# Token-wise roots in the opening, a stream loaded in five parts, value products that begin in their second bank, and a layout with 32 places for raw weights

## The chip, the cores and the metric

The kernel runs on 8 NeuronCores of one Trainium2 chip, two dies of four cores. Each core computes 64 of the 512 output tokens and needs the earlier tokens as context; no core talks to another. The time is that of the slowest core, in device microseconds, and the median of several executions is quoted.

## The reference, cut to what matters

```python
h = concatenate([meta, x])                       # 16 + 512 tokens, D_MODEL 1024
for layer in range(2):
    h = h + 0.5 * swiglu(rms_norm(h, g_ffn1[layer]), w_ffn1_in[layer], w_ffn1_out[layer])   # D_FF 2816
    u = rms_norm(h, g_mix[layer])
    if layer == 0:
        h = h + attn_mixer(u, w_attn_in, b_f, w_attn_out)   # 8 stick-breaking + 8 forgetting heads of 64
    else:
        h = h + pool_mixer(u, w_pool, scale)                # trailing means over 2, 4, 8, 16 tokens
    h = h + 0.5 * swiglu(rms_norm(h, g_ffn2[layer]), w_ffn2_in[layer], w_ffn2_out[layer])
return rms_norm(h, g_final)[:, 16:]
# rms_norm(x, g) = x * rsqrt(mean(x * x) + 1e-6) * g ; everything is float32
```

## The kernel before, in words

**Stages.** A core holds the stream `h` turned (channels on 128 partitions, DK = 8 tiles, T = 528 tokens in two halves of HALF = 264). The first feed-forward of layer 0 and the keys and values are computed for all 528 tokens, everything later for the core's own Q = 80 tokens, and the last feed-forward for 64. So the stages are: opening (load `h`, squares, norm), first feed-forward in three blocks of 8, 8 and 6 tiles, keys (K), queries (Q), values with attention (V), output projection (O), two feed-forwards of 66 units each, the pooling mixer, and the last feed-forward.

**The weights.** They come as 300 units of 128x1024 float32 (512 KB each), in the order of use, all issued by SyncE (SP) in its one in-order queue: `fetch(u)` waits until the place of unit u is free and starts its transfer. The places are `raw` (RAW = 7), `freed_raw` (6, free once the first feed-forward's operands are dead), `more_raw` (8, free when the eight V units are used: `wait_ge(unit_done, V_AT + DK)`) and `kv_raw` (9, free pair by pair with `pv_done`). That is 30. A plan at build time gives each unit its place. Units 113 to 120 are the first in `more_raw`; in the layout after the change it is units 115 to 122, by the same plan. Up to the third last stage a weight is split in two float32r parts: ScalarE writes `w_hi` (L982), VectorE the rest `w_lo` (L1288), into a ring of four units, and TensorE takes three products (high by high, high by low, low by high). The pooling mixer and the last feed-forward use the raw float32 places directly (L884, L921, L942), so there a place is free when TensorE has used it.

**The opening.** The eight tiles of `h` come by eight transfers, `x_landed[k]`. ScalarE squares a tile (L996), VectorE adds it to `sumsq` (L1336), `column_sums` (L493) sums over the partitions with a matrix of ones, so that every partition has all 528 sums. ScalarE splits unit 0 (`high_steps(1)`) and takes the roots (L1000), VectorE splits unit 0 (`low_steps(1)`) and takes 128x528 reciprocals into `rinv` (L1341), then `normed(k)` (L1346) scales the tiles. `keep_warm` (L551) is a train of products on constants that nobody reads, 9 before the sums and 6 behind them (each float32 product is two instructions in the records). `plain_products` (L524) then computes units 0 to 3, 192 instructions of 264 columns; the later tiles of a block come by seven products in place of eight (`group`, L587), whose operands VectorE and ScalarE combine. L621 is the second product of a block.

**The value stage.** In each turn i of the loop at L771, TensorE does `values(i)` (24 products into each of the two banks of a pair, L503), `pair_scores(i)` (L711, L717), `turn_values(i)` (five transposes into `psum[0]`, L685) and `turn_probs(i - 1, ...)` (L727). VectorE meanwhile does the masks, the maximum (L1538) and `values_out(i)`: it copies the first bank (L1519, 112x512) and then the second (L1520, 80x128). From the third turn on, `values(i)` begins with a wait for both copies of the turn before:

```python
elif i > 1:
    pe.wait_ge(v_ready, i)
```

GpSimd's queue issues `wf`, `bf_col` and `pad_row` (the forget gate's weights, its bias and the padding) as soon as the constants have landed, and four rows much later.

Of the kernel before, what the change touches and what calls it, by code (L numbers as in the profile page):

```python
# [49 lines left out]
RAW = 7  # L50
# [12 lines left out]
WARM = (9, 6)  # L63
# [124 lines left out]
def trunk(nc, xT, weights, w_fg, b_fg, pad, gains_d, pool_scale, g_final, consts_d, out):  # L188
    ctx = ExitStack()
    with ctx:  # L190
# [11 lines left out]
        consts = sb("consts", [P, C_COLS])  # L202
# [4 lines left out]
        wf = sb("wf", [P, DK * NH])  # L207
        wf_hi = sb("wf_hi", [P, DK * NH], F32R)
        wf_lo = sb("wf_lo", [P, DK * NH], F32R)
        bf_col = sb("bf_col", [NH, 1])  # L210
        pad_row = sb("pad_row", [NH, T])
# [3 lines left out]
        o_hi = sb("o_hi", [P, O_SPLIT, Q], F32R)  # L215
        o_lo = sb("o_lo", [P, O_SPLIT, Q], F32R)
        o_all = sb("o_all", [P, DK, Q])

# [3 lines left out]
        sums.close()  # L222
        fg, fg_l, decay = square[0:NH, 0, :], square[0:NH, 1, :], sumsq[0:NH, :]
# [11 lines left out]
        sb("mixing_gap", [P, T], F32, mixing)  # L235
# [62 lines left out]
        freed_raw = sb("freed_raw", [P, FREED, UNIT])  # L298

# [9 lines left out]
        x_landed = [sem(f"x_landed{k}") for k in range(DK)]  # L309
        consts_landed = sem("consts_landed")  # L310
        gains_landed = sem("gains_landed")
        fg_landed = sem("fg_landed")
# [18 lines left out]
        v_turned, v_ready = sem("v_turned"), sem("v_ready")  # L331
# [39 lines left out]
        def k_of(m):  # L371
            return kv[:, m, 0:T]

# [72 lines left out]
        def _(sp):  # L446
# [15 lines left out]
            for k in range(DK):  # L462
                sp.dma_start(h[:, k, :], xT[:, k, :]).then_inc(x_landed[k], 16)
            for u in range(UNITS):
                fetch(u)
                if u == 4:
                    sp.dma_start(consts[:, :], consts_d).then_inc(consts_landed, 16)
# [6 lines left out]
        def _(pool):  # L474
            nc.gpsimd.memset(ones[:, :], 1.0).then_inc(set_up, 1)
            nc.gpsimd.memset(eps_col[:, :], EPS).then_inc(set_up, 1)
            pool.wait_ge(consts_landed, 16)
            pool.dma_start(wf[:, :], w_fg).then_inc(fg_landed, 16)
            pool.dma_start(bf_col[:, :], b_fg).then_inc(fg_landed, 16)
            pool.dma_start(pad_row[:, :], pad).then_inc(fg_landed, 16)  # L480
# [8 lines left out]
        def _(pe):  # L489
# [39 lines left out]
            def plain_products():  # L529

                for k in range(DK + BEHIND):
# [5 lines left out]
                    if k >= BEHIND:  # L537
                        if k == BEHIND:
                            pe.wait_ge(lo_ready, 2)
                        plain_step(1, 1, k - BEHIND)  # L540
                for u in (2, 3):
# [6 lines left out]
            def keep_warm(n):  # L548

                for _ in range(n):  # L550
                    nc.tensor.matmul(psum[2][:, 0, :], ones[:, :], gate_s[:, 0:512], start=True, stop=True)  # L551
# [46 lines left out]
            column_sums(3)  # L598
# [66 lines left out]
            def values(i):  # L665
# [5 lines left out]
                elif i > 1:  # L671
                    pe.wait_ge(v_ready, i)
                for k in range(DK):
# [291 lines left out]
        def _(act):  # L965
# [99 lines left out]
            for k in range(DK):  # L1065
                act.wait_ge(x_landed[k], 16)
# [747 lines left out]
```

## Time and the profile before

| | us |
|---|---|
| median of 3 executions (848.92 to 849.80) | 849.13 |
| the profiled execution | 852.99 |
| its span on the slowest core (core 1) | 850.4 |
| the other cores' spans | 847.5 to 850.3 |

| engine | busy us | share |
|---|---|---|
| TensorE matmul | 802.6 | 94% |
| VectorE | 561.6 | 66% |
| ScalarE | 434.3 | 51% |

The span runs from the first to the last instruction of a core; the profiled execution's own time is 2.6 us more than it. The shares are means over stages with different limits, so the views below go stage by stage. A "granted clock" of 1.00 is 2.4 GHz for TensorE, 0.50 is 1.2 GHz. The DMA share is the mean busy share of the core's 16 DMA engines.

### The profile page before, as it was taken

The page shows a single profiled execution, that of the slowest core. Times are in us where ns is not written, and L with a number is a line of the kernel's source. Part 1 is how long each engine was busy: PE and PEld are TensorE (multiplying, and loading weights), DVE is VectorE, ACT ScalarE, POOL GpSimd, SP SyncE. Part 2 cuts the span into 40 slices and gives each one's busy share as a digit, 9 for nine tenths or more (in the row PEclk, how much of TensorE's full clock was granted, in tenths as well). Part 3 has the DMA queues.
Part 4 walks back from the last instruction along what each step waited for, and adds up shares of the span by engine and source line. Part 5 has one row for each costly group of instructions (what it writes and reads, how often), then busy time and mean ns, then how long its engine had stood idle before and what let it go on. Part 6 is the DMA issues. An engine that isn't in the chain of part 4 may idle for free.

```text
span 850.4 us, 13696 instructions; the slowest of 8 cores (847.5 to 850.4 us)
## 1 busy us (share of the span) xinstructions
PE 802.6 (94%) x5459; PEld 646.7 (76%) x5459; DVE 561.6 (66%) x788; ACT 434.3 (51%) x703; POOL 4.3 (1%) x13
## 2 busy tenths in 40 slices
PE   8889999999999999999999999999999999987675
PEld 3889999999999999999998888566665666641111
DVE  5989954599853598676447666589998999820001
ACT  4556632366641366544325444588888888710001
POOL 0000000000000000000000000000000000000000
PEclk9899999999999999999999999999999999999999
DMA  8513362133352132672227233999999999999995
GB/s 245 165 51 100 99 172 77 50 100 100 100 163 86 50 94 75 167 236 77 90 86 221 76 100 100 272 328 329 317 337 312 328 337 316 332 319 330 320 336 171
DMA packets 45309, 160.84 MB, mean 189 GB/s; under 512 B 5288, under 2 KB 5544, under 8 KB 45248
## 3 DMA queue, kind: packets, MB, share of 16 engines
q1 hardware_dynamic: 44800, 159.28, 59.8%
q8 instruction: 43, 0.70, 0.3%
q0 software_dynamic: 288, 0.57, 0.2%
q14 instruction: 18, 0.15, 0.1%
q10 hardware_dynamic: 160, 0.13, 0.0%
HBM read 159.70 MB, written 0.26 MB: 188 GB/s over the span
## 4 chain that ended last, share of the span: by engine, by line
PE 79%; DMA 10%; DVE 7%; ACT 2%; issue 1%; SPq 1%; DVEq 0%; ACTq 0%
PE pair L587 23%; PE pair L621 15%; PE pair L816 14%; PE pair L503 11%; PE pair L840 7%; DMA more_raw<-weights 5%; DMA kv_raw<-weights 4%; PE pair L765 2%; DVE w_lo L1288 1%; PE pair L660 1%; PE pair L921 1%; DMA raw<-weights 1%; PE pair L711 1%; ACT w_hi L982 1%; PE pair L741 1%
## 5 line engine op out<-in xcount | busy, mean ns | idle before, releaser
L982 ACT ACTIVATE w_hi<-raw 128x512 fp32r<-128x512 f32 (+2 forms) x215 | 162.0, 768 | 123.0 <-PE pair L621 69.6
L1288 DVE TENSOR_TENSOR w_lo<-raw,w_hi 128x512 fp32r<-128x512 f32 (+2 forms) x215 | 183.6, 864 | 34.2 <-ACT w_hi L982 32.1
L587 PE MATMUL pair<-xs_hi,w_hi 128*128 128x264 f32 x560 | 159.1, 284 | 2.9 <-ACT pair L1038 2.0
L587 PE MATMUL pair<-xs_lo,w_hi 128*128 128x264 f32 x560 | 159.4, 285 | 0.0
L587 PE MATMUL pair<-xs_hi,w_lo 128*128 128x264 f32 x560 | 158.7, 283 | 0.0
L587 PEld LDWEIGHTS pair<-xs_hi,w_hi 128*128 128x128 f32 x560 | 105.4, 188 | 3.5 <-DVE w_lo L1288 2.6
L587 PEld LDWEIGHTS pair<-xs_hi,w_lo 128*128 128x128 f32 x560 | 105.4, 188 | 0.0
L587 PEld LDWEIGHTS pair<-xs_lo,w_hi 128*128 128x128 f32 x560 | 105.2, 188 | 0.0
L621 PE MATMUL pair<-hid_hi,w_hi 128*128 128x264 f32 x352 | 71.7, 285 | 0.0
L621 PE MATMUL pair<-hid_lo,w_hi 128*128 128x264 f32 x352 | 71.5, 285 | 0.0
L621 PE MATMUL pair<-hid_hi,w_lo 128*128 128x264 f32 x352 | 71.2, 283 | 0.0
L503 PE MATMUL pair<-x_hi,w_hi 128*128 128x264 f32 x256 | 53.7, 291 | 4.3 <-DVE kv L1520 3.5
L816 PE MATMUL pair<-w_hi,px_hi 128*80 128x512 f32 x176 | 55.8, 398 | 1.7 <-DVE w_lo L1288 0.6
L621 PEld LDWEIGHTS pair<-hid_lo,w_hi 128*128 128x128 f32 x352 | 54.7, 188 | 0.0
L621 PEld LDWEIGHTS pair<-hid_hi,w_lo 128*128 128x128 f32 x352 | 54.7, 189 | 0.0
L816 PE MATMUL pair<-w_lo,px_hi 128*80 128x512 f32 x176 | 54.6, 391 | 0.0
L1288 DVE TENSOR_TENSOR w_lo<-kv_raw,w_hi 128x1024 fp32r<-128x1024 f32 x41 | 49.8, 1223 | 7.1 <-ACT w_hi L982 5.8
L816 PE MATMUL pair<-w_hi,px_lo 128*80 128x512 f32 x176 | 54.4, 390 | 0.0
L621 PEld LDWEIGHTS pair<-hid_hi,w_hi 128*128 128x128 f32 x352 | 54.4, 189 | 0.0
L1288 DVE TENSOR_TENSOR w_lo<-freed_raw,w_hi 128x1024 fp32r<-128x1024 f32 x39 | 47.5, 1222 | 9.2 <-ACT w_hi L982 7.8
L503 PE MATMUL pair<-x_lo,w_hi 128*128 128x264 f32 x256 | 52.0, 285 | 0.0
L1454 DVE SCALAR_TENSOR_TENSOR h<-pair,h 128x528 f32<-128x528 f32 x24 | 17.0, 708 | 52.9 <-PE pair L621 52.5
(234 smaller groups left out, 1340.2 us busy)
## 6 DMA issues: line engine op xcount, KB each, us to landing
raw<-weights SPq DMA_DIRECT2D x124, 512.0 KB, 5.8
kv_raw<-weights SPq DMA_DIRECT2D x59, 512.0 KB, 19.3
more_raw<-weights SPq DMA_DIRECT2D x55, 512.0 KB, 19.0
freed_raw<-weights SPq DMA_DIRECT2D x54, 512.0 KB, 18.6
raw<-weights SPq DMA_DIRECT2D x8, 384.0 KB, 4.9
h<-xT SPq DMA_DIRECT2D x8, 264.0 KB, 6.8
consts<-constants SPq DMA_DIRECT2D x1, 688.0 KB, 14.2
scale_row<-pool_scale POOLq DMA_DIRECT2D x2, 128.0 KB, 7.2
```

The costliest lines, as they stand in the source:

```text
L503: mm = nc.tensor.matmul(psum[at][:, e, 0:HALF], w[:, blk], a[:, k, e * HALF:(e + 1) * HALF], start=(k == 0 and w is whi and a is x_hi), st ...
L587: mm = nc.tensor.matmul(to, w[:, blk], a[:, j, k, :], start=j < 2 and k == i == 0, stop=k == DK // 2 - 1 and i == 2, skip_group_check=True)
L621: mm = nc.tensor.matmul(psum[m % 4][:, e, 0:HALF], w[:, blk], a[:, l, e * HALF:(e + 1) * HALF], start=(l == 0 and w is whi and a is hid_hi ...
L660: mm = nc.tensor.matmul(psum[2][0:Q, e, :], a[:, k, 0:Q], w[:, e * 512:(e + 1) * 512], start=(k == 0 and a is x_hi and w is whi), stop=(k ...
L711: mm = nc.tensor.matmul(scores(h)[:, e, :], q_t[rows, m, :], kv[rows, m, at], start=True, stop=h == 0, skip_group_check=True)
L741: mm = nc.tensor.matmul(head_out(m)[rows, :], v_of(m)[0:kn, j, rows], p_turn[m % 2][0:kn, j, e * Q:(e + 1) * Q], start=j == 0, stop=j == N ...
L765: mm = nc.tensor.matmul(psum[0][0:Q, e, :], a, w[:, at], start=m == i == 0, stop=m == DK - 1)
L816: mm = nc.tensor.matmul(psum[1][0:n, c % 2, :], a[:, k, 0:n], w[:, at], start=(k == 0 and a is px_hi and w is whi), stop=(k == DK - 1 and ...
L840: mm = nc.tensor.matmul(psum[0][0:n, e, :], a[:, c % 2, t, 0:n], w[:, at], start=(begin and a is ph_hi and w is whi), stop=(end and w is wlo))
L982: nc.scalar.activation(ring_of(step)[0][:, 0:source.shape[-1]], source, ACT.Copy).then_inc(hi_ready, 1)
L1288: nc.vector.tensor_tensor(lo[:, 0:n_cols], source, hi[:, 0:n_cols], ALU.subtract).then_inc(lo_ready, 1)
L1454: nc.vector.scalar_tensor_tensor(two(h[:, m, :]), pair(m % 4), 0.5, two(h[:, m, :]), ALU.mult, ALU.add)\
```

## The change

Five edits, all in the diff:

1. **Roots by token.** The sums over partitions come out token by token: six products with one column each (`TOKENS`: four groups of 128 tokens and two of 8) give the sums in six columns of `psum[3]`. ScalarE takes the roots of 128x4 and 8x2 values, VectorE their reciprocals, and TensorE spreads the six columns to all partitions again with six products against the identity, into `psum[2]`. `normed(k)` reads the reciprocals from there. `keep_warm` runs 11 and 2 times instead of 9 and 6, into `psum[1]`, and units 2 and 3 wait until `normed` is done with `psum[2]`.
2. **The stream in five parts.** `h` comes by five transfers (tiles 0-1, 2-3, 4-5, 6, 7). The identity comes by a transfer of its own (64 KB) ahead of unit 0; the other constants are packed without it and without `sel`.
3. **Second bank first.** `values(i)` does the products of k = 0 and 1 for the second bank (e = 1) ahead of those for the first. Before the second bank it waits for `v_tail`, before the first for `v_ready`; `values_out` copies the second bank first.
4. **Layout.** `sel`, `pad_row`, `wf` and its parts, `o_hi`, `o_lo` and `o_all` go to memory that is free at their time; RAW becomes 9, so there are 32 places.
5. **Late small loads.** For that reason GpSimd's queue issues `wf` only when the last block's first products are done (unit_done 60) and `pad_row` at unit_done 68.

```diff
...
...
 UNIT = 8 * P
-RAW = 7
+RAW = 9
 FREED = 6
...
 PLAIN = 2
-WARM = (9, 6)
+WARM = (11, 2)
+X_PARTS = ((0, 2), (2, 4), (4, 6), (6, 7), (7, 8))
+TOKENS = [(e * HALF + a, n) for a, n in ((0, P), (P, P)) for e in range(2)] + [(e * HALF + 2 * P, HALF - 2 * P) for e in range(2)]
 PRODUCTS = 7
...
         rinv = sb("rinv", [P, T])
-        consts = sb("consts", [P, C_COLS])
+        consts = sb("consts", [P, C_SEL])
         ones = sb("ones", [P, P])
...
         eps_col = sb("eps_col", [P, 1])
-        wf = sb("wf", [P, DK * NH])
-        wf_hi = sb("wf_hi", [P, DK * NH], F32R)
-        wf_lo = sb("wf_lo", [P, DK * NH], F32R)
         bf_col = sb("bf_col", [NH, 1])
-        pad_row = sb("pad_row", [NH, T])
+        root_cols = sb("root_cols", [P, len(TOKENS)])
+        rinv_cols = sb("rinv_cols", [P, len(TOKENS)])
         stats = sb("stats", [Q, 2, 3])
...
         h_tok = sb("h_tok", [Q, D])
-        o_hi = sb("o_hi", [P, O_SPLIT, Q], F32R)
-        o_lo = sb("o_lo", [P, O_SPLIT, Q], F32R)
-        o_all = sb("o_all", [P, DK, Q])
-
         sums = ExitStack()
...
         sums.close()
+        outs = ExitStack()
+        o_all = sb("o_all", [P, DK, Q], F32, outs)
+        outs.close()
         fg, fg_l, decay = square[0:NH, 0, :], square[0:NH, 1, :], sumsq[0:NH, :]
...
         probs = [sb(f"probs{i}", [Q, T], F32, mixing) for i in range(2)]
-        sb("mixing_gap", [P, T], F32, mixing)
+        o_hi = sb("o_hi", [P, O_SPLIT, Q], F32R, mixing)
+        o_lo = sb("o_lo", [P, O_SPLIT, Q], F32R, mixing)
+        sb("mixing_gap", [P, T - 2 * O_SPLIT * Q], F32, mixing)
         turned = sb("turned", [KTILE, 2 * NKT * 2 * Q], F32, mixing)
...
         freed_raw = sb("freed_raw", [P, FREED, UNIT])
+        wf = sb("wf", [P, DK * NH])
+        wf_hi = sb("wf_hi", [P, DK * NH], F32R)
+        wf_lo = sb("wf_lo", [P, DK * NH], F32R)
 
...
         unit_done = sem("unit_done")
-        x_landed = [sem(f"x_landed{k}") for k in range(DK)]
+        x_landed = [sem(f"x_landed{k}") for k in range(len(X_PARTS))]
+        ident_landed, rinv_spread = sem("ident_landed"), sem("rinv_spread")
         consts_landed = sem("consts_landed")
         gains_landed = sem("gains_landed")
-        fg_landed = sem("fg_landed")
+        fg_landed, pad_landed = sem("fg_landed"), sem("pad_landed")
         rows_landed = sem("rows_landed")
...
         q_out, q_turned, q_ready = sem("q_out"), sem("q_turned"), sem("q_ready")
-        v_turned, v_ready = sem("v_turned"), sem("v_ready")
+        v_turned, v_tail, v_ready = sem("v_turned"), sem("v_tail"), sem("v_ready")
         stick_s_done, fox_s_done = sem("stick_s_done"), sem("fox_s_done")
...
 
+        pad_row = kv[0:NH, DK - 1, T:2 * T]
+        sel = h_tok[0:NH, 0:NH * Q]
+
         def v_of(m):
...
             sp.dma_start(gains[:, :, :], gains_d).then_inc(gains_landed, 16)
-            for k in range(DK):
-                sp.dma_start(h[:, k, :], xT[:, k, :]).then_inc(x_landed[k], 16)
+            for i, (a, b) in enumerate(X_PARTS):
+                sp.dma_start(h[:, a:b, :], xT[:, a:b, :]).then_inc(x_landed[i], 16)
+            sp.dma_start(ident, consts_d[:, 0:P]).then_inc(ident_landed, 16)
             for u in range(UNITS):
...
                 if u == 4:
-                    sp.dma_start(consts[:, :], consts_d).then_inc(consts_landed, 16)
+                    sp.dma_start(consts[:, P:C_SEL], consts_d[:, P:C_SEL]).then_inc(consts_landed, 16)
             for e in range(2):
...
             pool.wait_ge(consts_landed, 16)
+            pool.dma_start(bf_col[:, :], b_fg).then_inc(fg_landed, 16)
+            pool.dma_start(sel, consts_d[0:NH, C_SEL:C_COLS]).then_inc(fg_landed, 16)
+            pool.wait_ge(unit_done, K_AT - DK)
             pool.dma_start(wf[:, :], w_fg).then_inc(fg_landed, 16)
-            pool.dma_start(bf_col[:, :], b_fg).then_inc(fg_landed, 16)
-            pool.dma_start(pad_row[:, :], pad).then_inc(fg_landed, 16)
+            pool.wait_ge(unit_done, K_AT)
+            pool.dma_start(pad_row, pad).then_inc(pad_landed, 16)
 
...
                         plain_step(1, 1, k - BEHIND)
+                pe.wait_ge(x_normed, DK)
                 for u in (2, 3):
...
                 for _ in range(n):
-                    nc.tensor.matmul(psum[2][:, 0, :], ones[:, :], gate_s[:, 0:512], start=True, stop=True)
+                    nc.tensor.matmul(psum[1][:, 0, :], ones[:, :], gate_s[:, 0:512], start=True, stop=True)
 
...
             pe.wait_ge(square_added, DK)
-            column_sums(3)
+            for j, (t0, n) in enumerate(TOKENS):
+                mm = nc.tensor.matmul(psum[3][0:n, 0, j:j + 1], sumsq[:, t0:t0 + n], ones[:, 0:1], start=True, stop=True)
+            mm.then_inc(sums_done, 1)
+            pe.wait_ge(ident_landed, 16)
+            pe.wait_ge(rinv_ready, 1)
+            for j, (t0, n) in enumerate(TOKENS):
+                at = t0 % HALF
+                mm = nc.tensor.matmul(psum[2][:, t0 // HALF, at:at + n], rinv_cols[0:n, j:j + 1].to_broadcast([n, P]),
+                                      ident[0:n, 0:n], start=True, stop=True)
+            mm.then_inc(rinv_spread, 1)
             keep_warm(WARM[1])
...
                 elif i > 1:
-                    pe.wait_ge(v_ready, i)
-                for k in range(DK):
+                    pe.wait_ge(v_tail, i)
+                whi, wlo = ring_of(step_of(u))
+                for e in (1, 0):
+                    if e == 0 and i > 1:
+                        pe.wait_ge(v_ready, i)
+                    for k in range(2):
+                        blk = slice(k * P, (k + 1) * P)
+                        for w, a in ((whi, x_hi), (whi, x_lo), (wlo, x_hi)):
+                            nc.tensor.matmul(psum[2 if i == 1 else 0][:, e, 0:HALF], w[:, blk],
+                                             a[:, k, e * HALF:(e + 1) * HALF],
+                                             start=(k == 0 and w is whi and a is x_hi), stop=False)
+                for k in range(2, DK):
                     if i == 0 and k == DK // 2:
...
             nc.scalar.preload_act_table_set("sqrt_and_others")
-            for k in range(DK):
-                act.wait_ge(x_landed[k], 16)
-                squares(0, k)
+            for i, (a, b) in enumerate(X_PARTS):
+                act.wait_ge(x_landed[i], 16)
+                for k in range(a, b):
+                    squares(0, k)
             act.wait_ge(set_up, 2)
             high_steps(1)
-            column_root(0, 3)
+            act.wait_ge(sums_done, 1)
+            nc.scalar.activation(root_cols[:, 0:4], psum[3][:, 0, 0:4], ACT.Sqrt, scale=1.0 / D, bias=eps_col[:, 0:1])
+            rest = TOKENS[-1][1]
+            nc.scalar.activation(root_cols[0:rest, 4:6], psum[3][0:rest, 0, 4:6], ACT.Sqrt, scale=1.0 / D,
+                                 bias=eps_col[0:rest, 0:1]).then_inc(root_ready, 1)
             nc.scalar.preload_act_table_set("silu_and_others")
...
             act.wait_ge(consts_landed, 16)
-            nc.scalar.activation(sel_r[:, :, :], consts[0:NH, C_SEL:C_SEL + NH * Q].rearrange("p (a q) -> p a q", a=NH),
+            nc.scalar.activation(sel_r[:, :, :], sel.rearrange("p (a q) -> p a q", a=NH),
                                  ACT.Copy).then_inc(sel_ready, 1)
...
                 to = xa[:, k, :] if k < 4 else xb[:, k - 4, :]
-                nc.vector.scalar_tensor_tensor(to, h[:, k, :], gain(G_FFN1, k), rinv[:, :], ALU.mult, ALU.mult)\
+                nc.vector.scalar_tensor_tensor(two(to), two(h[:, k, :]), gain(G_FFN1, k), pair(2), ALU.mult, ALU.mult)\
                   .then_inc(x_normed, 1)
...
             low_steps(1)
-            column_rinv(0)
+            dve.wait_ge(root_ready, 1)
+            rest = TOKENS[-1][1]
+            nc.vector.reciprocal(rinv_cols[:, 0:4], root_cols[:, 0:4])
+            nc.vector.reciprocal(rinv_cols[0:rest, 4:6], root_cols[0:rest, 4:6]).then_inc(rinv_ready, 1)
             dve.wait_ge(gains_landed, 16)
+            dve.wait_ge(rinv_spread, 1)
             normed(0)
...
             dve.wait_ge(fg_step, 4)
-            nc.vector.tensor_tensor(decay, decay, pad_row[:, :], ALU.add).then_inc(fg_step, 1)
+            dve.wait_ge(pad_landed, 16)
+            nc.vector.tensor_tensor(decay, decay, pad_row, ALU.add).then_inc(fg_step, 1)
             keys(4)
...
                 kn = KEYS[-1][1]
-                nc.vector.tensor_copy(v_of(i)[:, 0:4, :], psum[0][0:KTILE, 0, :].rearrange("p (j c) -> p j c", j=4))
-                nc.vector.tensor_copy(v_of(i)[0:kn, 4, :], psum[0][0:kn, 1, 0:P]).then_inc(v_ready, 1)
+                nc.vector.tensor_copy(v_of(i)[0:kn, 4, :], psum[0][0:kn, 1, 0:P]).then_inc(v_tail, 1)
+                nc.vector.tensor_copy(v_of(i)[:, 0:4, :], psum[0][0:KTILE, 0, :].rearrange("p (j c) -> p j c", j=4))\
+                  .then_inc(v_ready, 1)
 
```

## Rows read from the trace of the kernel before

**Rows 1.** Busy time by stage: us, PE, PEld, DVE, ACT, POOL, clock, DMA share, GB/s.
```profile
64.00:388.00 324.00, 323.45 (x2662) 323.24 (x2661) 228.49 (x366) 161.40 (x306) 0.00 (x0) 1.00 0.38 111
...
536.00:553.00 17.00, 16.31 (x97) 8.03 (x94) 9.85 (x13) 9.38 (x19) 0.00 (x0) 1.00 1.00 295
...
786.00:824.00 38.00, 26.49 (x100) 5.14 (x100) 1.82 (x4) 0.95 (x2) 0.00 (x0) 1.00 0.99 327
```

**Rows 2.** The chain that ended last: start us, us, what.
```profile
17.46 3.45 DVE rinv L1341
...
63.51 52.73 PE pair L587 x432
...
352.57 34.88 PE pair L621 x288
...
766.01 20.22 DMA more_raw<-weights
```

**Rows 3.** Timeline of SP's queue: the first transfers into more_raw.
```profile
533.25 5.29 SPq L459 DMA_DIRECT2D more_raw<-weights  x8
```

**Rows 4.** Timeline of TensorE: the product with the last unit, and its wait.
```profile
842.91 1.08 PE L942 MATMUL pair<-more_raw,ph_last 128*64 128x512 f32 x4 [0.18 <-DMA more_raw<-weights]
```

**Rows 5.** Timeline of ScalarE and VectorE in the opening.
```profile
15.23 1.06 ACT L982 ACTIVATE w_hi<-raw 128x1024 fp32r<-128x1024 f32 x1 [1.53 <-DMA raw<-weights]
16.20 0.69 ACT L1000 ACTIVATE square<-pair,eps_col 128x528 f32<-128x528 f32 x1
...
16.32 1.23 DVE L1288 TENSOR_TENSOR w_lo<-raw,w_hi 128x1024 fp32r<-128x1024 f32 x1 [1.71 <-ACT w_hi L982]
...
20.94 1.45 DVE L1346 SCALAR_TENSOR_TENSOR xa<-h,gains,rinv 128x528 f32<-128x528 f32 x2
```

**Rows 6.** Timeline of TensorE in the opening: idle products and column sums.
```profile
1.55 10.71 PE L551 MATMUL pair<-gate_s,ones 128*128 128x512 f32 x18 [1.55 <-DVE gate_s L1417]
...
14.67 1.16 PE L493 MATMUL pair<-sumsq,ones 128*128 128x264 f32 x4 [2.41 <-DVE sumsq L1336]
...
15.66 5.31 PE L551 MATMUL pair<-gate_s,ones 128*128 128x512 f32 x12
```

**Rows 7.** The closing norm's small instructions, nearest in shape.
```profile
845.55 0.40 PE L905 MATMUL pair<-norm,fold 128*64 128x1 f32 x8 [1.56 <-ACT scratch L1256]
845.99 0.26 ACT L1259 ACTIVATE norm<-pair,eps_col 128x1 f32<-128x1 f32 x1 [0.58 <-PE pair L905]
846.28 0.16 DVE L1673 RECIPROCAL norm<-norm 128x1 f32<-128x1 f32 x1 [1.48 <-ACT norm L1259]
```

**Rows 8.** Busy time by microsecond in the opening, columns as in rows 1.
```profile
7.00:8.00 1.00, 1.00 (x4) 0.52 (x3) 0.18 (x1) 0.64 (x1) 0.00 (x0) 1.00 0.85 220
...
13.00:14.00 1.00, 0.00 (x0) 0.00 (x0) 0.80 (x2) 0.70 (x2) 0.00 (x0) 1.00 0.94 348
```

**Rows 9.** TensorE alone, by microsecond: us, PE busy, clock, DMA share, GB/s.
```profile
25.00:26.00 1.00, 1.00 (x5) 0.50 0.87 287
...
31.00:32.00 1.00, 1.00 (x10) 1.00 0.77 201
```

**Rows 10.** Timeline of TensorE: its first wait in the seven products.
```profile
56.22 0.36 PE L587 MATMUL pair<-xs_hi,w_hi 128*128 128x264 f32 x1 [1.97 <-ACT pair L1038]
```

**Rows 11.** Who waited for whom in the value stage: total us, times, longest.
```profile
PE pair L503 <- DVE kv L1520: 3.5, 6, 0.6
```

**Rows 12.** Timeline of the value stage's turn at 482 us.
```profile
481.95 0.67 DVE L1519 COPY kv<-pair 112x512 f32<-112x512 f32 x1
...
482.54 0.28 DVE L1520 COPY kv<-pair 80x128 f32<-80x128 f32 x1
...
482.97 0.48 PE L503 MATMUL pair<-x_hi,w_hi 128*128 128x264 f32 x2 [0.58 <-DVE kv L1520]
```

**Rows 13.** Timeline of ScalarE at the last block's end.
```profile
357.71 0.74 ACT L991 ACTIVATE x_hi<-h,gains 128x528 fp32r<-128x528 f32 x1 [2.84 <-DVE h L1454]
```

**Rows 14.** DMA issues of GpSimd: the forget gate's weights, size, us to landing.
```profile
wf<-w_fg POOLq DMA_DIRECT2D x1, 32.0 KB, 2.9
```

## The prediction, made before the change was run

> **What bounds the kernel now.** I read three views: busy time by stage, the chain that ended last, and SP's timeline. By stage [rows 1], TensorE is busy for 323.45 of 324 us between 64 and 388 us, at a DMA share of 0.38. From 536 us the share is 1.00, and at 786 to 824 us it is 0.99 with TensorE busy for 26.49 of 38. So there are two bounds in a row. Up to some 533 us compute sets the pace; there a saving moves everything behind it. The end is the weight stream: the last product waits for its transfer [rows 4], and the chain has long DMA pieces from 766 us [rows 2].
>
> The two join where SP issues the first unit into `more_raw`, at 533.25 us, set free by the last value product [rows 3]. From there the queue is full until the last unit, used at 842.91 us [rows 4]. In the plan before, units 113 to 299 are loaded in that stretch: 187 in 309.7 us, **1.66 us a unit**. The end is therefore: time of that release, plus 1.66 us for each unit not loaded yet, plus a closing part that is not touched (850.4 - 842.9 = 7.5 us). A saving before the release passes through whole, a saved TensorE microsecond behind it gives nothing.
>
> In the opening the chain is VectorE's: the reciprocals take 3.45 us from 17.46 us [rows 2], then come the scaling, the splits and the combinations, until TensorE runs without a gap from 63.51 us [rows 2].
>
> **The change, part by part.**
>
> *Roots by token.* Before, unit 0's `w_hi` begins at 15.23 us, the root follows on ScalarE at 16.20, VectorE splits `w_lo` from 16.32, then comes the reciprocal, and `normed(0)` starts at 20.94 us [rows 5]. After, with unit 0 landing as before: `w_lo` releases VectorE at 17.46, where the reciprocal starts now [rows 2]. The roots are done by then: the sums start at 14.67 us [rows 6], are twelve instructions of one column, each between 0.05 us (eight in 0.40 [rows 7]) and 0.29 (four of 264 columns in 1.16 [rows 6]); I take 0.1, nearer the first in shape, with 128 instead of 64 columns of weights. That is 1.2 us, and two roots of 0.26 follow [rows 7]. At 0.29 the sums would end at 18.2, the roots at 18.7, 1.2 us behind the split. Two reciprocals of 0.16 [rows 7] end at 17.8. The spread has eight instructions of 128 columns and four of 8: an idle instruction of 512 columns takes 5.31 / 12 = 0.44 us [rows 6], so 0.11 each for the eight, 0.05 for the four, 1.1 us, and 0.2 us to come out: 19.1 us. So `normed(0)` starts **1.8 us earlier**. At the lower clock the spread costs 1.1 us more (0.7 earlier).
>
> The scaling itself reads the reciprocals from PSUM; I give it the same price as today's 1.45 us for two [rows 5], since the key and value copies, too, read PSUM at full pace; a copy of 512 columns takes 0.67 us [rows 12]. An eighth more per tile would be 0.1 us each, eight times, 0.8 us at worst.
>
> *Stream in five parts.* Rows of 2,112 bytes per partition become 4,224 for the first three parts. While `h` comes, the engines are 0.85 busy at 220 GB/s; at 13 to 14 us, when weights with 4,096-byte rows come, 0.94 busy at 348 [rows 8]. The stream has 2.16 MB: 9.8 us at the one rate, 6.2 at the other. Nothing to gain is the one bound (the start could be slow by itself, all cores begin at once), the other is 2.8 us after the ramp in the first microseconds; I take half, 1.4 us. The identity in front of unit 0, 0.066 MB in short rows, takes 0.3 us at the slow rate. Together unit 0 lands 1.1 us earlier, and `w_hi`, `w_lo` and all behind them with it. A floor stops this: 11 `keep_warm` are four instructions more than 18, so they end near 12.26 + 4 x 0.44 = 14.0 us [rows 6]; sums 1.2, roots 0.5, reciprocals 0.4, spread 1.3 give 17.4 us, 3.6 us before 20.94. So the opening saves **2.9 us** (1.8 + 1.1), from 0 (lower clock, dear sums, no faster stream) to 3.6.
>
> The table of DMA costs in the Trainium skill (DMA: Bandwidth & Descriptors, Why a DMA increments its semaphore by 16 and not by 1) says that on the older generations 2 KiB per partition already saturates the engines. By it longer rows bring nothing here; the rate in [rows 8] speaks for some gain, but not for its cause.
>
> TensorE has room: `keep_warm(2)` is 1.8 us, about as long as two scalings and two splits take. Its first wait in the seven products is for ScalarE and lasts 1.97 us [rows 10], so its 192 plain products may start 2 us later, relative to VectorE, at no cost. The lower clock in that stretch is there now as well: 0.50 at 25 us, 1.00 at 31 [rows 9]. The wait of unit 2 for `normed(7)` is empty, that tile is needed for units 0 and 1.
>
> *Second bank first.* Six times TensorE waits for the copies, 3.5 us in all [rows 11]. In the turn shown the first copy starts at 481.95, the second ends at 482.82, TensorE starts at 482.97 after 0.58 us idle [rows 12]. After: the short copy ends at 482.23, TensorE goes at 482.39, as soon as its transposes are through, and has six products of 0.12 us (52.73 / 432 [rows 2]) = 0.73 us to do, until 483.1; the long copy ends at 482.9 as today, 0.15 us of signal included it is there at 483.0. The whole wait is gone: **3.5 us**, less 0.1. If the six products had to wait after all, 0; if half the turns keep 0.3 us, 2.5. The next chain of the turn is ScalarE's and VectorE's softmax, whose results TensorE needs a turn later. The first use of the output projection waits for the same long copy, as now.
>
> *32 places.* At the release two more units are on the chip: units 113 and 114 are issued before it, at a share far from full. Two units less are due behind it: 2 x 1.66 = **3.3 us**. Between 536 and 553 us the rate is 295 GB/s, 327 at 786 to 824 [rows 1]; by these it is 3.2 to 3.6. From below: 0 if the queue starved in between for places, but the share of 1.00 there excludes most of it.
>
> *Late small loads.* `wf` is issued when the last block's first products end, 352.57 us [rows 2], and takes 2.9 us [rows 14]: 355.5. ScalarE must then copy it and `sel`, at most 2 x 1.06 us (the split of a larger tile [rows 5]), before its next work at 357.71, ahead of which it idles for 2.84 us [rows 13]. Cover enough; a delay would be caught up in the next seven turns, which have such an idle time too. Behind ScalarE's wait stand the splits of later units, but the ring holds four, of 4.4 us each (34.88 / 8 [rows 2]). `pad_row` is read four key units later. GpSimd has nothing else queued. The moved tiles cost nothing that a row shows.
>
> Sum: 2.9 + 3.4 + 3.3 = 9.6 us. The profiled execution took 852.99 us (span 850.4, 2.6 us around it), so it becomes 843.4. It lies 3.9 us over the median of 849.13, whose runs agree within 0.9 us; nothing in the terms depends on that, so the median becomes **839.5 us**.
>
> **Rivals.**
>
> 1. *The stream comes no faster.* A 512-byte-row transfer is even put in front of unit 0. Then the opening saves 1.8 - 0.3 = 1.5 us: 849.1 - 8.2 = 840.9 us. For it: the slow microseconds are also the first ones. Chance 0.21. This is also where the rule of the Trainium skill named above would lead (DMA: Bandwidth & Descriptors).
> 2. *The opening gives nothing:* the clock is low when the spread comes, after an idle time of TensorE of some 2 us, the sums are dear, and the adds set the pace. 849.1 - 6.7 = 842.4 us. For it: the clock falls to 0.50 in this stretch today [rows 9]. Against: with the 2.41 us gap ahead of the sums [rows 6] it stayed up. Chance 0.13.
> 3. *The places do not pay:* the transfers behind the release slow down, or have waits for places of their own. 849.1 - 6.3 = 842.8 us. Against: the share of 1.00 and 0.99. Chance 0.08.
> 4. *Slower:* with four idle runs less behind the sums, TensorE's clock stays at 1.2 GHz through all 192 plain products. They take 0.22 us each (264 columns at 1.2 GHz), 42 us instead of 23, from 20.5 us (behind two scalings and the first two splits): until 63, and the first two of the seven products until 68, where the next one starts at 56.22 today [rows 10]. The opening then loses 12 us instead of saving 2.9: 849.1 + 12 - 6.7 = 854.4 us. It decides from some 9 us of loss, that is with more than half of these products at the low clock. Against: today the clock is back within 6 us once TensorE has work without a break. Chance 0.04.
>
> The forecast has 0.54. The range reaches from the floors of all three parts (3.6 + 3.5 + 3.6 = 10.7: 838.4, and 1.4 for what I may have missed) to rivals 2 and 3, with the 0.8 us of a dearer scaling on the later one: **837.0 to 843.6**. Two tenths of a percent, 1.7 us, is about what a measurement can tell from no change; below 847.4 is faster. All cases but the fourth and small shares of the second and third lie there: faster 0.93, same 0.03, slower 0.04.
>
> **What would show it.** `normed(0)` starts near 18.0 us instead of 20.94; the first gap-free stretch near 60.6. The waits of L503 for the copies fall from 3.5 us to under 0.5. SP's first transfer into `more_raw` is issued at 533.25 - 6.3 = 527.0 us, and the last unit's product comes 1.66 x 185 = 306.4 us later, not 309.7. If the release comes at 527 and the end does not, the places failed; if the start of the gap-free stretch stays at 63.5, the opening; if the gap-free stretch comes past 70 with a clock of 0.50 ahead of it, the fourth rival holds. I am wrong, too, if the DMA share behind the release is under 0.95.

## The result, and the profile after

The changed kernel took **842.63 us** in the median of four executions, the kernel before 849.21 in the same measurement. The ratio is 0.992, 95% interval 0.990 to 0.9939. Timed a second time, beside other variants, it was 0.9934 (0.9915 to 0.9952). Some executions on these chips are disturbed and slower, one of the changed kernel's four (889 us) among them: they count in the medians but in no ratio and no range (the other three took 842.12 to 843.00, 842.27 in the median), and for one group of four kernels all of them were, so that only the openings of their profiles are used below. The profiled execution took 842.27 us, its span on the slowest core (core 3) is 840.4 us, the other cores' spans are 837.3 to 840.3.

By stage, for core 3 (columns as in [rows 1]):

```profile
14.00:17.00 3.00, 1.61 (x8) 1.62 (x8) 2.45 (x3) 1.50 (x2) 0.00 (x0) 0.67 1.00 345
17.00:20.00 3.00, 2.17 (x14) 2.09 (x13) 0.22 (x2) 1.68 (x3) 0.00 (x0) 0.50 1.03 298
20.00:25.00 5.00, 5.00 (x12) 2.69 (x12) 3.40 (x7) 2.85 (x7) 1.17 (x2) 0.50 0.98 333
25.00:28.00 3.00, 1.77 (x13) 1.57 (x13) 3.00 (x6) 1.83 (x4) 0.00 (x0) 0.96 1.05 337
536.00:553.00 17.00, 16.14 (x96) 7.98 (x94) 9.13 (x13) 8.47 (x17) 0.00 (x0) 1.00 1.00 307
786.00:824.00 38.00, 26.88 (x108) 6.01 (x108) 1.82 (x4) 0.95 (x2) 0.00 (x0) 0.96 0.99 326
```

The last two rows are as those of before [rows 1]: the weight stream still sets the end, at a share of 1.00 and 0.99. The first four are to be held against the same stretches of the kernel before, on its core 1:

```profile
14.00:17.00 3.00, 2.33 (x8) 1.48 (x9) 1.29 (x2) 1.75 (x3) 0.00 (x0) 1.00 0.98 341
17.00:20.00 3.00, 3.00 (x9) 1.33 (x8) 3.00 (x2) 1.18 (x1) 0.00 (x0) 1.00 0.90 263
20.00:25.00 5.00, 2.12 (x10) 1.01 (x8) 4.72 (x9) 3.25 (x8) 0.90 (x2) 0.92 1.01 339
25.00:28.00 3.00, 2.19 (x8) 1.88 (x9) 3.00 (x6) 1.42 (x3) 0.80 (x2) 0.50 0.81 261
```

The granted clock was 1.00 until 20 us there and 0.50 (1.2 GHz) from 25 us on; now it is low earlier, 0.67 and then 0.50 from 14 to 25 us, and back by 28. The timelines of TensorE, ScalarE and VectorE of core 3 in that stretch:

```profile
1.55 11.27 PE L564 MATMUL pair<-gate_s,ones 128*128 128x512 f32 x22 [1.55 <-DVE gate_s L1454]
15.38 2.04 PE L612 MATMUL pair<-ones,sumsq 128*128 128x1 f32 x12 [2.56 <-DVE sumsq L1373]
18.25 2.99 PE L618 MATMUL pair<-consts,rinv_cols 128*128 128x128 f32 x12 [0.83 <-DVE rinv_cols L1461]
21.18 3.78 PE L564 MATMUL pair<-gate_s,ones 128*128 128x512 f32 x4
```
```profile
7.69 2.61 ACT L1028 ACTIVATE square<-h 128x528 f32<-128x528 f32 x4 [5.67 <-DMA h<-xT]
11.51 1.18 ACT L1028 ACTIVATE square<-h 128x528 f32<-128x528 f32 x2 [1.21 <-DMA h<-xT]
...
14.47 1.06 ACT L1014 ACTIVATE w_hi<-raw 128x1024 fp32r<-128x1024 f32 x1
17.46 0.26 ACT L1104 ACTIVATE root_cols<-pair,eps_col 128x4 f32<-128x4 f32 x1 [1.93 <-PE pair L612]
```
```profile
12.19 3.15 DVE L1373 TENSOR_TENSOR sumsq<-sumsq,square 128x528 f32<-128x528 f32 x4 [0.94 <-ACT square L1028]
15.56 1.23 DVE L1325 TENSOR_TENSOR w_lo<-raw,w_hi 128x1024 fp32r<-128x1024 f32 x1 [0.23 <-ACT w_hi L1014]
17.89 0.18 DVE L1460 RECIPROCAL rinv_cols<-root_cols 128x4 f32<-128x4 f32 x1 [1.10 <-ACT root_cols L1106]
...
21.35 1.44 DVE L1383 SCALAR_TENSOR_TENSOR xa<-h,gains,pair 128x528 f32<-128x528 f32 x2 [3.25 <-PE pair L618]
```

The 3.45 us of reciprocals [rows 2] are gone, 0.18 and a shorter one have come for them. But `normed(0)` starts at 21.35 us, where core 1 had 20.94 before [rows 5]; over the eight cores the mean is 20.78 after and 20.75 before. The gap-free stretch starts as late as before, in the chain that ended last (start us, us, what):

```profile
63.89 52.73 PE pair L600 x432
...
815.53 17.43 DMA kv_raw<-weights
```

In the value stage the copies have changed places, and TensorE starts the value products at 482.29 us, while the long copy is still running (timeline of the turn that answers to [rows 12]):

```profile
481.45 0.86 PE L759 MATMUL pair<-consts,probs 80*112 80x80 f32 x10
481.87 0.28 DVE L1561 COPY kv<-pair 80x128 f32<-80x128 f32 x1
...
482.07 0.68 DVE L1562 COPY kv<-pair 112x512 f32<-112x512 f32 x1
482.29 0.36 PE L702 MATMUL pair<-x_hi,w_hi 128*128 128x264 f32 x1
```

The wait of [rows 11] is gone. SP's queue and the last unit, to be held against [rows 3, 4]:

```profile
530.11 5.37 SPq L467 DMA_DIRECT2D more_raw<-weights  x8
```
```profile
833.00 1.08 PE L974 MATMUL pair<-kv_raw,ph_last 128*64 128x512 f32 x4 [0.18 <-DMA kv_raw<-weights]
```

The release came at 530.11 us instead of 533.25 (527.0 was forecast), and the last unit's product 302.9 us behind it instead of 309.7 (306.4 was forecast). SP had issued 115 units before the release, 113 before the change.

### The profile page after: what moved, and what is told of

It is laid out like the page before. It is cut to its first block, busy times and chain, and to the rows that moved or that the text cites. A ratio compares the mean times of both kernels' runs of the same rounds, so it can differ in the third digit from the quotient of the medians.

```text
span 840.4 us, 13730 instructions; the slowest of 8 cores (837.3 to 840.4 us)
## 1 busy us (share of the span) xinstructions
PE 801.4 (95%) x5475; PEld 648.4 (77%) x5475; DVE 558.3 (66%) x789; ACT 434.0 (52%) x704; POOL 4.8 (1%) x14
## 4 chain that ended last, share of the span: by engine, by line
PE 83%; DMA 8%; DVE 5%; ACT 2%; issue 1%; SPq 0%; DVEq 0%; ACTq 0%
PE pair L600 23%; PE pair L643 15%; PE pair L848 14%; PE pair L515 10%; DMA kv_raw<-weights 7%; PE pair L872 7%; PE pair L953 2%; PE pair L797 2%; PE pair L702 2%; DVE w_lo L1325 1%; PE pair L682 1%; DMA h<-xT 1%; PE pair L743 1%; PE pair L773 1%; PE pair L974 1%
## 5 line engine op out<-in xcount | busy, mean ns | idle before, releaser
L1014 ACT ACTIVATE w_hi<-raw 128x512 fp32r<-128x512 f32 (+2 forms) x222 | 169.5, 778 | 114.6 <-PE pair L643 69.5
L1325 DVE TENSOR_TENSOR w_lo<-raw,w_hi 128x512 fp32r<-128x512 f32 (+2 forms) x222 | 191.7, 875 | 34.9 <-ACT w_hi L1014 32.0
L1325 DVE TENSOR_TENSOR w_lo<-freed_raw,w_hi 128x1024 fp32r<-128x1024 f32 x37 | 44.9, 1218 | 10.5 <-ACT w_hi L1014 9.9
L515 PE MATMUL pair<-x_hi,w_hi 128*128 128x264 f32 x224 | 46.7, 289 | 0.8 <-issue 0.8
L1014 ACT ACTIVATE w_hi<-freed_raw 128x1024 fp32r<-128x1024 f32 x37 | 39.0, 1058 | 16.3 <-PE pair L515 14.7
L1325 DVE TENSOR_TENSOR w_lo<-kv_raw,w_hi 128x1024 fp32r<-128x1024 f32 x36 | 43.9, 1223 | 3.8 <-ACT w_hi L1014 2.4
```

Source lines behind the costliest of these rows:

```text
L515: mm = nc.tensor.matmul(psum[at][:, e, 0:HALF], w[:, blk], a[:, k, e * HALF:(e + 1) * HALF], start=(k == 0 and w is whi and a is x_hi), st ...
L1014: nc.scalar.activation(ring_of(step)[0][:, 0:source.shape[-1]], source, ACT.Copy).then_inc(hi_ready, 1)
L1325: nc.vector.tensor_tensor(lo[:, 0:n_cols], source, hi[:, 0:n_cols], ALU.subtract).then_inc(lo_ready, 1)
```

## The experiments

Three marks tell the parts of the change apart in every profile; I give their means over the eight cores: the start of `normed(0)`, the release of `more_raw` (SP's first transfer into it), and the rest of the span behind the release. Ratios are to the kernel before in the same measurement, with 95% intervals.

| kernel | `normed(0)` | release | rest of span | ratio |
|---|---|---|---|---|
| before, first profile | 20.75 | 533.01 | 316.1 | 1 |
| before, again | 20.36 | 532.62 | 310.8 | 1 |
| changed | 20.78 | 529.60 | 309.7 | 0.9920 (0.9900 to 0.9939) |
| changed, second timing | 20.65 | 529.51 | 309.7 | 0.9934 (0.9915 to 0.9952) |
| 7 raw places | 20.60 | 529.44 | 310.8 | 0.9963 (0.9950 to 0.9977) |
| old value order | 20.21 | 532.57 | 308.3 | 0.9960 (0.9946 to 0.9973) |
| old opening | 20.65 | 529.49 | 308.9 | 0.9932 (0.9919 to 0.9946) |
| places only | 20.37 | 532.72 | 309.8 | 0.9962 (0.9948 to 0.9976) |
| clock held | 19.92 | 528.73 | 310.1 | 0.9903 (0.9879 to 0.9928) |
| clock held, eight transfers | 20.64 | 529.47 | 309.9 | 0.9919 (0.9897 to 0.9941) |

**Seven raw places.**

```diff
-RAW = 9
+RAW = 7
```

> The changed kernel with 7 raw places instead of 9 (30 in all), nothing else. Theory A (the end is the weight stream; each unit that is on the chip before the last value product saves its transfer, 1.65 us): 3.3 us slower than the changed kernel, so some 3.4 us faster than the kernel before. Rival B (the profiles show 6.4 us less between the release and the last unit, so the places pay twice what the plan says): 6 us slower than the changed kernel, almost level with the kernel before but for the second bank. Rival C (places do not matter): level with the changed kernel.

Measured: 844.34 us against 847.87, 0.37% faster than the kernel before, while the changed kernel without its new opening gained 0.68% in the same measurement. The two places are worth the difference, 0.31% or 2.6 us, and the intervals don't touch; so both rivals, 6 us and nothing, have fallen. The two kernels differ in the opening as well, which by the run after next is worth nothing.

**The value products in the old order.**

```diff
-                    pe.wait_ge(v_tail, i)
+                    pe.wait_ge(v_ready, i)
...
-                for e in (1, 0):          # k = 0, 1 for the second bank, then for the first
+                for k in range(2):        # k outside, the two banks in turn, as in in_step
```

and the two copies exchanged.

> The changed kernel with the value products and the copies in the old order. Theory A: TensorE idles 0.58 us in six turns again, 3.4 us slower than the changed kernel, 3.3 us faster than the kernel before; the release of the last places moves from 529.6 to 533 us in the mean over the cores. Rival: the order of the products hides only part, under 2 us slower.

Measured: 844.54 us against 847.87. The waits are back, in the slowest core's profile to the digit (total us, times, longest):

```profile
PE pair L701 <- DVE kv L1561: 3.5, 6, 0.6
```

Between `normed(0)` and the release there are 512.36 us, with the new order 508.82 (changed) and 508.84 (old opening): 3.5 us, exactly the wait, as theory A has it. By the medians it is 844.54 - 841.97 = 2.6 us against the kernel with the old opening, which differs from this one in the opening as well.

**The old opening.** Column sums with the matrix of ones, roots and reciprocals of 128x528, 9 and 6 idle products, eight transfers, no early identity; the rest as changed.

```diff
-WARM = (11, 2)
+WARM = (9, 6)
...
-            for j, (t0, n) in enumerate(TOKENS):
-                mm = nc.tensor.matmul(psum[3][0:n, 0, j:j + 1], ...)
+            column_sums(3)
...
+            column_root(0, 3)
...
+            column_rinv(0)
```

> The changed kernel with the opening of the kernel before: column sums with the matrix of ones, 128x528 roots and reciprocals, 9 and 6 idle products, eight transfers for the stream, no transfer of the identity of its own. Theory A (the opening's saving was eaten by the low clock and the later adds): within 0.5 us of the changed kernel, 6.6 us faster than the kernel before; the first scaling at 20.7 us in the mean over the cores. Rival (the new opening does save, and something later gives it back): 1 to 3 us slower than the changed kernel.

Measured: 841.97 us against 847.87, ratio 0.9932, where the changed kernel has 0.9920 and 0.9934. `normed(0)` starts at 20.65 us with the old opening and at 20.78 and 20.65 with the new one. By the times alone the rival's 1 us could still be there, since each interval is over 1 us wide to either side. The marks say more: over four profiles with the old opening `normed(0)` starts at 20.53 us in the mean (20.36 to 20.75), over five with the new one, unchanged, at 20.51 (20.21 to 20.78). The new opening gives nothing that can be seen.

**The kernel before, again.**

> The kernel before, unchanged, for a second profile of it. Between the first transfer into more_raw and the product with the last unit the first profile has 308.6 us in the mean over the cores, 1.650 us a unit; the changed kernel 302.2, 1.634 a unit. If the rate differs by execution, this one shows 305 to 307 us; if it belongs to the kernel, 308 to 309 again.

Measured: 846.89 us, and the rest of the span behind the release is 310.8 us in the mean, not 316.1; the closing part is the same. From the release to the product with the last unit it took 303.3 us, 1.62 a unit, even less than the 305 to 307 that were expected if the rate differs by execution. The rate does differ, and in the first profile of before, 852.99 us where the timed executions had 848.9 to 849.8, the stream was 5.3 us slower than in this one. The difference of 6.4 us between the first two profiles behind the release is mostly this.

**Where the opening's gain went.** Of the next four kernels (the changed one again, one with eight transfers, one that holds the clock, one with both) the openings of the profiles are used, and no times.

> The changed kernel itself, beside the variants and under the same number of rounds: 0.8% faster than the kernel before if the first measurement holds. Second bank (3.4 us) and places (3.3 us) together make 6.7 us of 848, 0.79%; a rest of more than 1 us would have to belong to the opening.

Measured, by its opening: `normed(0)` starts at 20.32 us in the mean, the spread takes 3.0 us on seven cores and 2.4 on the eighth. For the time, "changed, second timing" of the table stands in its place; what was expected of that one:

> The changed kernel beside the last variants. By the first eight runs: 6 to 6.6 us faster than the kernel before (second bank 3.4, places 2.5 to 3.3, opening 0).

Measured: 843.76 against 849.72 us, ratio 0.9934: 5.6 us, a little under the range expected.

**Eight transfers in the new opening.**

```diff
-X_PARTS = ((0, 2), (2, 4), (4, 6), (6, 7), (7, 8))
+X_PARTS = ((0, 1), (1, 2), (2, 3), (3, 4), (4, 5), (5, 6), (6, 7), (7, 8))
```

> The changed kernel with the stream in eight transfers again. Theory A (the coarse parts bring no faster stream and make the last four adds of VectorE run one behind the other, ending at 15.3 instead of 14.6 us): the sums start 0.6 us earlier and the kernel is some 0.6 us faster than the changed one. Rival (longer rows do help, by my forecast 1.4 us): up to 1.4 us slower.

Measured: `normed(0)` at 20.61 us, the sums begin at 14.62 us in the mean, with the five parts at 14.88 and 14.68 in two profiles. That is 0.1 to 0.3 us, inside what two profiles of one kernel differ by. Neither theory's effect is seen; the number of transfers hardly matters.

**The clock held.**

```diff
-WARM = (11, 2)
+WARM = (14, 2)
...
             mm.then_inc(sums_done, 1)
+            keep_warm(1)
             pe.wait_ge(ident_landed, 16)
```

> The changed kernel with 14 idle products instead of 11 ahead of the sums, and one more between the sums and the spread. Theory A (the clock falls in the 2.6 us of idle time ahead of the sums, and that makes the sums and the spread cost 5.0 us instead of 2.3): the granted clock from 14 to 21 us is 1.00, the sums end near 16.5, the first scaling starts 2 us earlier, near 18.8 us in the mean, and the kernel is 2 us faster than the changed one. Rival (the small products are slow by themselves, whatever the clock): sums and spread keep their 2.0 and 3.0 us, and nothing changes but a delay of up to 0.5 us from the trains.

Measured: the granted clock is 1.00 from 14 to 25 us on all eight cores. The spread takes 1.6 us on every core instead of 3.0, the sums 1.1 instead of up to 2.0. `normed(0)` starts at 19.68 us in the mean. So the products cost what they do because of the clock, as theory A says; but the train of 14 ends behind the adds, the sums start at 15.6 to 16.2 us, and that takes back part: 1.1 us from one profile's mean of the changed kernel and 0.6 from the other's, where 2 was expected.

**The clock held with 13 idle products ahead and eight transfers** (`WARM = (13, 2)`, `keep_warm(1)` in between):

> The same with 13 idle products ahead of the sums, one between, and the stream in eight transfers. If both theories hold, the first scaling starts near 18.2 us and the kernel is 2.5 us faster than the changed one; if only the clock counts, as the run with 14.

Measured: `normed(0)` at 19.84 us in the mean, as in the run with 14. Seven cores keep the clock; core 3 loses it between the sums and the spread, has a spread of 3.0 us and starts `normed(0)` at 21.13.

**The clock held (14 and one, five transfers), timed.**

> The changed kernel with 14 idle products ahead of the sums and one between sums and spread, timed again. Its first profile has the clock at 1.00 from 14 to 25 us on all eight cores, the spread in 1.6 us instead of 3.0, and the first scaling at 19.7 us in the mean, where the changed kernel has 20.8 and 20.3 in two profiles. Theory A (the opening moves everything behind it one for one): 0.7 to 1.1 us faster than the changed kernel. Rival (what the opening gives is lost before the weight stream): level.

Measured: 841.99 against 849.72 us, ratio 0.9903 (0.9879 to 0.9928), beside 0.9934 (0.9915 to 0.9952) for the changed kernel in the same measurement. The medians differ by 1.8 us, the intervals overlap; `normed(0)` and the release moved by 0.7 and 0.8 us. It has the lowest ratio of all, and it is not shown to be faster than the changed kernel. Its timeline of TensorE on the slowest core, to be held against the one after:

```profile
11.76 4.88 PE L564 MATMUL pair<-gate_s,ones 128*128 128x512 f32 x11
16.48 1.12 PE L612 MATMUL pair<-ones,sumsq 128*128 128x1 f32 x12
17.53 1.13 PE L564 MATMUL pair<-gate_s,ones 128*128 128x512 f32 x2
18.49 1.60 PE L619 MATMUL pair<-consts,rinv_cols 128*128 128x128 f32 x12
```

The sums cost 1.12 us and the spread 1.60 with the clock up, 2.04 and 2.99 with it down. What it still lacks is the start: 16.48 us, since the idle train runs until then, while the adds end at 14.6 us in the mean over the cores.

**The clock held with eight transfers and one more idle product** (`WARM = (14, 2)`, `keep_warm(2)` in between):

> Eight transfers for the stream, 14 idle products ahead of the sums and two between sums and spread, so that no core loses the clock. Theory A: no later than the run with the five parts, first scaling at 19.5 us, 0.8 to 1.3 us faster than the changed kernel, the fastest of all. Rival (the train between sums and spread now delays the spread): as the changed kernel.

Measured: 843.04 us, ratio 0.9919; `normed(0)` at 20.64. The rival holds for the opening: the second idle product in between is in the way of the spread, which starts at 18.4 to 19.5 us instead of 17.5 to 18.7, and the gain of the held clock is gone again.

**The places alone.** Old opening and old value order, new layout.

> The opening and the value products of the kernel before, with the new layout and its 32 places. Theory A (two units of 1.65 us): 3.3 us faster than the kernel before, with the release of more_raw where it was. Rival (the layout's other moves, the late load of the gate's weights among them, cost something): less than 2 us faster.

Measured: 846.77 against 849.72 us, ratio 0.9962 (0.9948 to 0.9976): 3.2 us. The release is where it was, 532.72 us. Together with 2.6 us from the run with seven places this is what two units of 1.65 us should give, and the layout's other moves cost nothing that can be seen. The profiles alone show less: the rest of the span is 310.8 us in both profiles with 30 places at the usual pace and 308.3 to 310.1 in the seven with 32, a difference of 1.3 us between the means, of the size by which executions of one layout differ.

## Why the prediction held, and which step of it failed

The time was forecast as 839.5 us, range 837.0 to 843.6; it is 842.6. It was right that the kernel gets faster, and the time lies in the range, but three quarters of the way to its late end, because one of the three terms was not there: of 2.9 us for the opening nothing came. It came out as **rival 2** has it (the opening gives nothing, 842.4 us), to which I gave 0.13. That the time still lies in the range is due to the range, which was drawn to take in that rival, and not to the mechanism of the forecast.

*Two bounds in a row.* Shown. In the ten profiles of the table the start of `normed(0)` and the release keep their distance within 0.1 us, 512.26 to 512.36 with the old value order and 508.81 to 508.86 with the new one, and the DMA share behind it is 0.99 to 1.00 in the changed kernel.

*Second bank first, 3.4 us.* Right in mechanism and size: 3.5 us between the marks.

*32 places, 3.3 us.* Right: 3.2 and 2.6 us by two pairs of timed kernels. The prediction took the unit's 1.66 us from one execution with a slow stream; in the second profile of the kernel before it is 1.62.

*Roots by token, 1.8 us: this step failed.* The price of the spread was 1.1 us and 0.2 to come out, with "1.1 us more at the lower clock", and I took the upper clock. The clock was the lower one on all eight cores, and the spread took 3.0 us. From the start of the reciprocals to `normed(0)` I had 1.6 us; before it was 3.48 in the mean over the cores, after it is 3.46. With the clock held it is 2.13. So of the 1.8 us the clock took 1.3, and 0.5 was prices too low, the spread's above all: 1.6 us at the upper clock where I had 1.1, and 3.0 at the lower one where I had 2.2. The sums, for which 1.2 us were taken, lasted 1.2 to 2.0. The scaling that reads the reciprocals from PSUM costs what it did, 1.44 us for two.

I had seen the clock at 0.50 from 25 us on [rows 9] and the gap of 2.41 us behind which it stayed up [rows 6]. That was core 1. In the same trace cores 3 and 4 have gaps of 3.38 and 3.57 us ahead of the sums, and the clock at 0.50 from 17 to 20 us. After the change there are two gaps, with only one-column products between them, on core 3 of 2.56 and 0.83 us, and the long train that stood behind the sums before, 12 instructions in 5.31 us [rows 6], is gone. The longer train ahead of the sums did not close the first gap: it ended at 12.7 to 13.7 us, not at 14.0. Core 2 of the changed kernel loses the clock with a short first gap, between its sums (1.23 us) and the spread:

```profile
14.23 1.23 PE L612 MATMUL pair<-ones,sumsq 128*128 128x1 f32 x12 [0.58 <-DVE sumsq L1373]
17.55 2.99 PE L618 MATMUL pair<-consts,rinv_cols 128*128 128x128 f32 x12 [2.09 <-DVE rinv_cols L1461]
```

On that core neither gap alone is longer than the 2.41 us that the clock outlasted on core 1 before. Whether it is the sum of the two, or the one-column products between them, no run tells apart; the runs show that 14 idle products ahead of the sums and one or two behind them keep it up on all eight cores.

*Stream in five parts, 1.1 us: this failed as well.* The step took half the way from 220 to 348 GB/s [rows 8]. By 14 us a core had got 218 GB/s in the mean over seven profiles with eight transfers and 224 over seven with five, 3% more. Unit 0 did not come earlier: its `w_hi` starts at 14.8 us in the mean both in the four profiles with the old opening and in the seven with five transfers, and at 15.1 in the three with eight transfers and the early identity. By these means, which differ by up to 0.4 us between profiles of one opening, the identity cost about the 0.3 us that I had given it, and the longer rows brought about 0.3 us and not 1.4. ScalarE had no tile until 7.69 us, since the first transfer is twice as long, but the last add ends at 14.6 us in the mean with five parts as with eight. On core 3, the slowest, the adds came last: they end at 15.34 us, and the reciprocals wait for the roots. On cores 0, 2, 4 and 7 the split of unit 0 still ends last, as before. The Trainium skill (DMA: Bandwidth & Descriptors, Why a DMA increments its semaphore by 16 and not by 1) says of older generations that 2 KiB per partition saturates the engines already. The traces agree, with 3% between 2,112 and 4,224 bytes per partition.

*Late small loads, nothing.* Right, but barely. `wf` was issued at 353.15 us, 0.3 us behind the last of the block's first products, and took 4.1 us to land instead of 2.9 [rows 14]; ScalarE idled 2.85 us for it, and its copies ended when the next tile came:

```profile
357.24 0.26 ACT L1130 ACTIVATE wf_hi<-wf 128x64 fp32r<-128x64 f32 x1 [2.85 <-DMA wf<-w_fg]
357.40 0.72 ACT L1132 ACTIVATE sel_r<-h_tok 8x640 fp32r<-8x640 f32 x1
358.03 0.72 ACT L1023 ACTIVATE x_hi<-h,gains 128x528 fp32r<-128x528 f32 x1
```

*The fourth rival* (slower, the clock down through all plain products): the clock was down, from 15 to 25 us, but came back once TensorE was busy without a break, and from 28 to 31 us it was 1.00 on all eight cores, where five of the eight had 0.50 to 0.53 before. That saved nothing: the 192 products had room for it on either side; TensorE's first gap in the seven products is 2.01 us wide after, 1.97 before [rows 10].

## What to carry to other kernels

A chain that is cut into small products costs what TensorE's clock is then. Here the clock fell in a stretch of two gaps with one-column products between them. List all gaps of the stretch as they will be after the edit, look at every core of the trace and not only at the slowest, and price both levels. An idle train that holds the clock must end when the data come, or it takes back what it gives, as the second idle product between sums and spread did. Where a stream of transfers sets the end, places count by the number of units already loaded when the stream becomes full; take the unit's time from several executions, and make timed pairs rather than two profiles the judge.

## What the runs showed that was not expected

The pace of the saturated weight stream differs by execution: 316.1 and 310.8 us for the rest of the span in two profiles of the same kernel. A load of 32 KB by GpSimd's queue took 2.9 us to land when issued at 24 us and 4.1 us when issued at 353 us. One-column float32 products against 128 columns of weights take 0.09 us an instruction (1.12 us for twelve) at the full clock, and 0.17 (2.04 for twelve) at half of it. The clock of a stretch differs by core in one execution: with the old opening the granted clock from 17 to 20 us was 1.00 on six cores and 0.50 on two.
